# Stick-breaking attention: branch before queries, keys projected in two halves with four units' scores between, last two steps joined

## What was changed

The branch moves from fourth to second place (in the weight stream too). k is projected in two halves of the tokens: first the near half, tokens 0 to 511, for all row tiles (counted by `sb_near_done`), then two row tiles of the far half, then the scores of units 0 to 3, which need only the near half, then the other six row tiles. The crossed keys are evicted in two parts accordingly. Groups 0 and 1 get a step of their own after k, group 2 comes in the step of unit 4, and the last two steps become one. The places in PSUM are the same for all pairs now (`sb_places` goes).

```diff
+EARLY = 4
+STEPS = [((0, 1), None)] + [((2,) if s == EARLY else tuple(turned_groups(s)), s) for s in range(EARLY, N_UNITS)]
+STEPS += [((*turned_groups(N_UNITS), *turned_groups(N_UNITS + 1)), None)]
...
 def sb_turned(k, g):
-    return k.dps[:, 1 - g % 2, 0:HALF]
+    return k.dps[:, g % 2, 0:HALF]
 def sb_sums(k, h):
-    return k.dps[:, 1 - h, HALF:]
+    return k.dps[:, h, HALF:]
...
 # TensorE, one pair
-    dense(k, pe, blk + 1, 1, 0, *part, other_pair, use, "blk_done")
+    pe.wait_ge(k.sem("pool_lo_done"), i + 1)
+    dense(k, pe, blk + 1, 1, 0, lambda t: one(k.ya_hi, i), lambda t: one(k.ya_lo, i), 1, 1, use, "blk_done")
+    dense(k, pe, blk + 2, 0, 0, *part, 0, use + 1, "blk_done")
     pe.wait_ge(k.sem("sb_e_done"), i + 1)
...
-    dense(k, pe, blk + 2, 0, 0, *part, one_pair, use + 1, "blk_done")
-    if before is None:
-        pe.wait_ge(k.sem("pool_lo_done"), POOL_GROUPS)
-    dense(k, pe, blk + 3, 1, 0, lambda t: one(k.ya_hi, i), lambda t: one(k.ya_lo, i), 1, other_pair, use + 1, "blk_done")
+    dense(k, pe, blk + 3, 1, 0, *part, 1, use + 1, "sb_near_done", halves=(0,))
...
+    dense(k, pe, blk + 3, 1, 0, rows(k.h_hi), rows(k.h_lo), 2, 1, use + 1, None, last=False, halves=(1,))
+    pe.wait_ge(k.sem("pair0_out"), use + 3)
     pe.wait_ge(k.sem("sb_k_done"), i + 1)
     pe.wait_ge(k.sem("sb_y_done"), i + 1)
-    for s in range(N_UNITS + 2):
-        groups = turned_groups(s)
-        if 0 in groups:
-            pe.wait_ge(k.sem("pair0_out"), use + 3)
-            pe.wait_ge(k.sem("pair1_out"), use + 3)
+    for u in range(EARLY):
+        scores(u)
+    dense(k, pe, blk + 3, 1, 2, behind(k.h_hi, 2), behind(k.h_lo, 2), KT - 2, 1, use + 1, "blk_done", first=False, halves=(1,))
+    for groups, u in STEPS:
         for g in groups:
             turn(g)
-        if s < N_UNITS:
-            scores(s)
+        if u is not None:
+            scores(u)
         for g in groups:
             values(g)
...
 # VectorE, one pair
+    dve.wait_ge(k.sem("sb_ya_hi_done"), i + 1)
+    v.scalar_tensor_tensor(one(k.ya_lo, i), k.dps[:, 1, :], vec(k, "pool_scale", i), one(k.ya_hi, i).bitcast(F32),
+                           ALU.mult, ALU.subtract).then_inc(k.sem("pair1_out"), 1)
+    dve.wait_ge(k.sem("blk_done"), blk + 3)
+    v.scalar_tensor_tensor(k.sb_q[:, :], k.dps[:, 0, :], HD ** -0.5, k.inv[:, :], ALU.mult, ALU.mult)
...
+    dve.wait_ge(k.sem("sb_near_done"), i + 1)
+    v.tensor_tensor(k.sb_k[:, :], k.dps[:, 1, 0:HALF], k.inv[:, 0:HALF], ALU.mult).then_inc(k.sem("sb_k_done"), 1)
+    def keys_across(lo, hi):
+        for own, across in (HEADS, HEADS[::-1]):
+            ins = v.tensor_tensor(k.sb_kx[across, lo - CROSSED:hi - CROSSED], k.dps[own, 1, lo:hi], k.inv[own, lo:hi], ALU.mult)
+        return ins
+    keys_across(CROSSED, HALF)
     for u in range(N_UNITS):
...
-        if u == 0:
-            keys_across(*HEADS[::-1]).then_inc(k.sem(f"pair{one_pair}_out"), 1)
+        if u == EARLY - 1:
+            dve.wait_ge(k.sem("blk_done"), blk + 4)
+            keys_across(HALF, S).then_inc(k.sem("pair1_out"), 1)
...
 # ScalarE, one pair: the branch's ya_hi ahead of sb_v; the sigmoids of units 0 to 3 ahead of the steps
+    act.wait_ge(k.sem("blk_done"), i * 4 + (BLK["sb"] + 2))
+    a.activation(one(k.ya_hi, i), k.dps[:, 1, :], ACT.Copy, scale=vec(k, "pool_scale", i)).then_inc(k.sem("sb_ya_hi_done"), 1)
     act.wait_ge(k.sem("sb_vtr_done"), i + 1)
...
+    for u in range(EARLY):
+        fail(u)
+    for groups, u in STEPS:
...
 # the weight stream
-        for part in (*projections, branch):
+        for part in (projections[0], branch, *projections[1:]):
             put(part)
```

More of the change, by code:

```diff
@@ L547, in turned_groups @@
     return [g for u in turned_after(s) for g, t in enumerate(TURNS) if t[0] == u]
-assert max(len(turned_groups(s)) for s in range(N_UNITS + 2)) == 2
+EARLY = 4
+STEPS = [((0, 1), None)] + [((2,) if s == EARLY else tuple(turned_groups(s)), s) for s in range(EARLY, N_UNITS)]
+STEPS += [((*turned_groups(N_UNITS), *turned_groups(N_UNITS + 1)), None)]
+assert [g for groups, _ in STEPS for g in groups] == list(range(N_TURNS))
 def sb_z(k, u):
@@ L581, in sb_result_pe @@
     mm.then_inc(k.sem("sb_ot_done"), 1)
-def sb_places(before):
-    return (0, 1) if before is None else (1, 0)
 def sb_pair_pe(k, pe, i, before):
@@ L591, in sb_pair_pe @@
     blk, use = i * 4 + BLK["sb"], i * 2 + TILE["sb"] // 2
-    one_pair, other_pair = sb_places(before)
     part = (rows(k.h_hi), rows(k.h_lo), KT)
-    later = lambda x: lambda t: x[:, t + 4, :]
+    behind = lambda x, n: lambda t: x[:, t + n, :]
     if before is None:
-        dense(k, pe, blk, 0, 0, *part, one_pair, use, "blk_done")
+        dense(k, pe, blk, 0, 0, *part, 0, use, "blk_done")
     else:
-        dense(k, pe, blk, 0, 0, rows(k.h_hi), rows(k.h_lo), 4, one_pair, use, None, last=False)
+        dense(k, pe, blk, 0, 0, rows(k.h_hi), rows(k.h_lo), 4, 0, use, None, last=False)
         sb_result_pe(k, pe, before)
-        dense(k, pe, blk, 0, 4, later(k.h_hi), later(k.h_lo), 4, one_pair, use, "blk_done", first=False)
-    dense(k, pe, blk + 1, 1, 0, *part, other_pair, use, "blk_done")
+        dense(k, pe, blk, 0, 4, behind(k.h_hi, 4), behind(k.h_lo, 4), 4, 0, use, "blk_done", first=False)
+    pe.wait_ge(k.sem("pool_lo_done"), i + 1)
+    dense(k, pe, blk + 1, 1, 0, lambda t: one(k.ya_hi, i), lambda t: one(k.ya_lo, i), 1, 1, use, "blk_done")
+    dense(k, pe, blk + 2, 0, 0, *part, 0, use + 1, "blk_done")
     pe.wait_ge(k.sem("sb_e_done"), i + 1)
@@ L618, in scores @@
         if b >= SMALL and UNITS[u - 1][1] < SMALL:
-            pe.wait_ge(k.sem(f"pair{one_pair}_out"), use + 3)
+            pe.wait_ge(k.sem("pair1_out"), use + 3)
         w = (b + 1) * P
@@ L689, in sb_pair_dve @@
     blk = i * 4 + BLK["sb"]
-    one_pair, other_pair = sb_places(before)
     dve.wait_ge(k.sem("blk_done"), blk + 1)
-    v.tensor_tensor(k.sb_vt[:, :], k.dps[:, one_pair, :], k.inv[:, :], ALU.mult).then_inc(k.sem(f"pair{one_pair}_out"), 1)
-    dve.wait_ge(k.sem(f"pair{one_pair}_out"), i * 2 + (TILE["sb"] // 2 + 2))
+    v.tensor_tensor(k.sb_vt[:, :], k.dps[:, 0, :], k.inv[:, :], ALU.mult).then_inc(k.sem("pair0_out"), 1)
+    dve.wait_ge(k.sem("pair0_out"), i * 2 + (TILE["sb"] // 2 + 2))
     v.tensor_copy(k.sb_e[:, 0:1], k.sb_vt[:, 0:1])
@@ L700, in sb_pair_dve @@
         sb_result_dve(k, dve, before)
-    dve.wait_ge(k.sem("blk_done"), blk + 2)
-    v.scalar_tensor_tensor(k.sb_q[:, :], k.dps[:, other_pair, :], HD ** -0.5, k.inv[:, :], ALU.mult, ALU.mult)
-    for own, across in (HEADS, HEADS[::-1]):
[L704 to L715, removed]
+    dve.wait_ge(k.sem("sb_ya_hi_done"), i + 1)
[3 more added lines that the diff above has]
+    v.scalar_tensor_tensor(k.sb_q[:, :], k.dps[:, 0, :], HD ** -0.5, k.inv[:, :], ALU.mult, ALU.mult)
+    for own, across in (HEADS, HEADS[::-1]):
+        ins = v.scalar_tensor_tensor(k.sb_qx[across, :], k.dps[own, 0, HALF:], HD ** -0.5, k.inv[own, HALF:], ALU.mult, ALU.mult)
+    ins.then_inc(k.sem("pair0_out"), 1)
+    dve.wait_ge(k.sem("sb_near_done"), i + 1)
[5 more added lines that the diff above has]
+    keys_across(CROSSED, HALF)
     for u in range(N_UNITS):
@@ L753, in sb_pair_act @@
         sb_result_act(k, act, before)
+    act.wait_ge(k.sem("blk_done"), i * 4 + (BLK["sb"] + 2))
+    fixed_wait(k, act)
+    a.activation(one(k.ya_hi, i), k.dps[:, 1, :], ACT.Copy, scale=vec(k, "pool_scale", i)).then_inc(k.sem("sb_ya_hi_done"), 1)
     act.wait_ge(k.sem("sb_vtr_done"), i + 1)
@@ L756, in sb_pair_act, with fail @@
                  ACT.Copy).then_inc(k.sem("sb_v_done"), 1)
[L757 to L761, removed]
-            copy(g)
[L763 to L768, removed]
+    def fail(u):
+        act.wait_ge(k.sem("sb_z_done"), i * N_UNITS + (u + 1))
+        if u >= FAILS:
+            act.wait_ge(k.sem("sb_t_done"), i * N_TURNS + (UNIT_END[u - FAILS] + 1))
+        a.activation(sb_fail(k, u), sb_z(k, u), ACT.Sigmoid, scale=-1.0).then_inc(k.sem("sb_f_done"), 1)
+    for u in range(EARLY):
+        fail(u)
+    for groups, u in STEPS:
+        for g in groups:
+            copy(g)
+        if u is not None:
+            fail(u)
+        if u == KT + 2:
             take(0)
```

## What the kernel has to compute

```python
z = einsum('bhqd,bhkd->bhqk', q_i, k) * scale          # scale = 1/8
mask = k_pos < t_pos                                   # strictly causal
log_fail = where(mask, log_sigmoid(-z), 0.0)
suffix = cumsum(log_fail, reverse=True) - log_fail     # keys between s and t
a = where(mask, exp(log_sigmoid(z) + suffix), 0.0)
out = einsum('bhqk,bhkd->bhqd', a, v)
```

## Baseline

| | us |
|---|---|
| median of 3 runs | 2745.37 (2743.77 to 2746.74) |
| the profiled execution: its own time | 2747.61 |
| its span, first to last instruction | 2745.8 |
| PE busy | 2661.1 (97%) |
| DVE busy | 1196.3 (44%) |
| ACT busy | 647.7 (24%) |
| POOL busy | 1172.4 (43%) |

### Profiler output for the unedited kernel

How to read it: one execution, slowest core, us unless ns; L and a number is a source line. 1 busy time by engine, 2 the same in 40 slices (tenths; PEclk the granted TensorE clock), 3 DMA queues, 4 the chain that set the end, 5 groups by cost and what they waited for, 6 DMA issues and landing times.

```text
span 2745.8 us, 51941 instructions
## 1 busy us (share of the span) xinstructions
PE 2661.1 (97%) x21824; PEld 2081.8 (76%) x21824; DVE 1196.3 (44%) x1236; ACT 647.7 (24%) x908; POOL 1172.4 (43%) x1457
## 2 busy tenths in 40 slices
PE   8999999999999999999999989999999999999999
PEld 6666678888888888888888766666677777777777
DVE  7744421124422122212256664443555555553874
ACT  4433320001211001000123334443231212212321
POOL 7433325456555555545585631113322223232570
PEclk9999999999999999999999999999999999999999
DMA  3100001112111111111122200001111111113431
GB/s 132 40 32 32 32 24 46 53 46 107 50 50 46 46 52 47 46 53 46 46 77 85 85 31 16 15 16 60 37 37 52 34 37 44 44 53 118 174 123 62
DMA packets 41084, 152.72 MB, mean 56 GB/s; under 512 B 5600, under 2 KB 6112, under 8 KB 39008
## 3 DMA queue, kind: packets, MB, share of 16 engines
q1 hardware_dynamic: 30240, 106.01, 11.6%
q10 hardware_dynamic: 10688, 44.31, 4.2%
HBM read 129.34 MB, written 20.97 MB: 55 GB/s over the span
## 4 chain that ended last, share of the span: by engine, by line
PE 90%; DVE 4%; ACT 2%; issue 1%; POOL 1%; DMA 1%; ACTq 0%; DVEq 0%; POOLq 0%
PE dps L300 54%; PE dps L317 14%; PE aps L1701 6%; PE aps L1325 3%; PE aps L2493 2%; PE dps L652 2%; PE dps L643 2%; PE dps L1338 1%; PE aps L630 1%; PE dps L1346 1%; ACT mla_pt L1461 1%; PE aps L1603 1%; PE aps L1862 1%; DVE h_lo L362 1%; PE dps L2493 0%
## 5 line engine op out<-in xcount | busy, mean ns | idle before, releaser
L2659 POOL TENSOR_TENSOR w_hi<-w_raw,one 128x256 fp32r<-128x256 f32 x718 | 491.0, 714 | 1491.9 <-PE dps L300 1017.1
L2664 POOL TENSOR_TENSOR w_lo<-w_raw,w_hi 128x256 fp32r<-128x256 f32 x718 | 643.6, 926 | 0.5
L300 PE MATMUL dps<-h_hi,w_hi 128*128 128x512 f32 x1600 | 498.7, 393 | 14.8 <-POOL w_lo L2664 10.7
L300 PE MATMUL dps<-h_lo,w_hi 128*128 128x512 f32 x1600 | 494.4, 390 | 0.0
L300 PE MATMUL dps<-h_hi,w_lo 128*128 128x512 f32 x1600 | 493.9, 390 | 0.0
L300 PEld LDWEIGHTS dps<-h_hi,w_hi 128*128 128x128 f32 x1600 | 299.3, 188 | 81.5 <-POOL w_lo L2664 10.7
L300 PEld LDWEIGHTS dps<-h_lo,w_hi 128*128 128x128 f32 x1600 | 301.2, 188 | 63.0
L300 PEld LDWEIGHTS dps<-h_hi,w_lo 128*128 128x128 f32 x1600 | 301.0, 188 | 63.0
L317 PE MATMUL dps<-h_hi,w_hi 128*128 128x512 f32 x528 | 181.5, 415 | 5.3 <-ACT rw_b L2159 2.5
L317 PE MATMUL dps<-h_lo,w_hi 128*128 128x512 f32 x528 | 177.8, 406 | 3.0 <-ACT rw_lt L2208 2.5
L317 PE MATMUL dps<-h_hi,w_lo 128*128 128x512 f32 x528 | 175.1, 408 | 0.8 <-DVE rw_akt L2071 0.8
(11 more groups left out here) (473 smaller groups left out, 4014.3 us busy)
## 6 DMA issues: line engine op xcount, KB each, us to landing
w_raw<-w_stream SPq DMA_DIRECT2D x192, 512.0 KB, 3.4
gates<-gate_out ACTq DMA_DIRECT2D x16, 512.0 KB, 2.7
gate_ring<-gates ACTq DMA_DIRECT2D x14, 512.0 KB, 4.9
x_again<-x_t ACTq DMA_DIRECT2D x1, 4096.0 KB, 12.5
x_t<-x_res ACTq DMA_DIRECT2D x4, 1024.0 KB, 4.0
x_again<-x_t ACTq DMA_DIRECT2D x4, 1024.0 KB, 7.2
out_t<-row_x SPq DMA_DIRECT2D x16, 256.0 KB, 2.1
back<-branches ACTq DMA_DIRECT2D x7, 512.0 KB, 8.8
```

The source lines that it names most:

```text
L300: mm = k.nc.tensor.matmul(k.dps[0:rows, pair, h * HALF:(h + 1) * HALF], w[:, slot, sub + t, 0:rows], x(t)[:, h * HALF:(h + 1) * HALF], sta ...
L2659: g.tensor_tensor(k.w_hi[:, s, at], k.w_raw[:, s, at], ones, ALU.mult).then_inc(k.sem("w_hi_done"), 1)
L2664: return g.tensor_tensor(k.w_lo[:, s, at], k.w_raw[:, s, at], k.w_hi[:, s, at].bitcast(F32), ALU.subtract)
```

## A guess before measuring

TensorE, busy 2661.1 of 2745.8 us, was taken to set the end, so its idle and low-clock time count. Terms -11.2 - 9.3 + 2.4 + 22.7 + 6.8 - 1.2 + 0.8 = +11.0 us gave 2756.4 us, range 2750 to 2765.

## Measured

Change in run time: +0.44%.

Six runs of the changed kernel have a median of 2757.84 us (2755.91 to 2759.23), six of the kernel before 2745.78 us; the ratio is 1.0044, 95% interval 1.0032 to 1.0056. The change makes the kernel slower by 12 us, where 11.0 were forecast. The profiled execution took 2757.9 us, with a span of 2756.1 us against 2745.8 before.

A forecast was written before the change was run, and what follows sets the result against it.

The forecast's parts named there:

- old gap: TensorE's wait of up to 2.8 us before each pair's first transpose goes: minus 11.2 us in four pairs.
- low clock after the old gap: Start of the attention: 19.4 us at half clock go, at 0.48 us each, minus 9.3 us.
- waits at the new start of the attention: Values of groups 0 and 1 wait for their copies, 0.6 us a pair: plus 2.4 us.
- wait for q's weights: TensorE idles between branch and q for GpSimd's split, 7.6 us then three times 5.03: plus 22.7 us.
- low clock after it: Half clock at the start of q after its wait, 1.7 us lost in each pair: plus 6.8 us.
- last two steps joined: End of each pair: only the last wait for a copy shrinks, by some 0.3 us, minus 1.2 us.
- smaller things: Eight more changes of TensorE between dense and small matmuls, 0.1 us each: plus 0.8 us.
- Rival 1: Before q: the wait for its weights doesn't come, so minus 18.5 us, 2726.9 us; chance 5%.
- rival 2: At q: the wait comes but the clock holds or rises at once, plus 4.2 us, 2749.6 us; chance 8%.
- Rival 3: Clock falls twice, at q and in the small matmuls after k: plus 21.7 us, 2767 us; chance 14%.

The follow-up runs named there:

- experiment 5: Kernel before, with 12 dense matmuls of no use in the 2.8 us gap ahead of each pair's first transpose: 2737.13 us, ratio 0.9965.
- experiment 7: Kernel before with the last two steps joined and nothing else: 2745.40 us against 2746.62, ratio 0.9998.
- Experiments 1 and 2: Changed kernel with the branch after q instead of after v: 2755.72 us; with the branch behind the first scores, v also in halves: 2734.85 us.
- experiment 4: Changed kernel with dense matmuls of no use (27 in the first pair, 21 in the others) while TensorE waits for q's weights: 2751.12 us, ratio 1.0021.
- experiment 6: Changed kernel, but in pairs 2 to 4 VectorE makes sb_e only after GpSimd has split q's weights: 2757.24 us, ratio 1.0042.

## Afterwards

### Why the prediction held

Point by point, in the order of its sum:

| term | forecast, us | measured, us | from |
|---|---|---|---|
| old gap | -11.2 | -11.2 | no wait for sb_kx is left |
| low clock after the old gap | -9.3 | -9.1 (runs: -8.2 to -9.6) | experiment 5: -7.5 in the attention, -1.6 at the start of the next stage |
| waits at the new start of the attention | +2.4 | +1.0 | 0.24 us a pair |
| wait for q's weights | +22.7 | +21.4 | 6.50 + 3 x 4.98 |
| low clock after it | +6.8 | +8.2 | lengths of q, 51.8 us against 4 x 10.88 |
| last two steps joined | -1.2 | -0.3 to -0.4 | 0.91 to 0.84 us of waits a pair, experiment 7 |
| smaller things | +0.8 | +0.3 to +0.4 | what is left of the profile's difference |
| sum | +11.0 | +10.3 | spans of the two profiled executions |
| runs | | +12.1 | ratio 1.0032 to 1.0056 |

The step that was said to decide did: the block that takes v's slot has only the branch's 1.36 us as cover for 6.1 us of split. Experiments 1 and 2 show it from both sides, as the wait moves with the branch and goes when the branch goes behind the scores. That this costs the clock as well, and how much, is shown by experiment 4.

Several sizes were off by about 1 us, in both directions, and that the sum came within 1 us of the profile is partly luck. Too high were the waits for q's weights (by 1.3) and those for the copies (by 1.4); too low was the cost of the low clock behind q's wait (by 1.4), and the joined steps won 0.8 to 0.9 less than forecast.

The first pair's wait was 6.5 us and not 7.6, since the low parts of its split took 4.73 us beside the pooling and not 5.85. The order of VectorE's instructions does not explain it, as it is the same in experiment 4, where they took 5.84. What differs is sb_e, which ran beside them: in the changed kernel it was the longer one. VectorE's time line of the changed kernel, and VectorE's and GpSimd's of experiment 4:

```profile
76.88 1.79 DVE L692 TENSOR_TENSOR sb_e<-sb_vt 128x1023 f32<-128x1023 f32 x1
```

```profile
76.94 1.22 DVE L694 TENSOR_TENSOR sb_e<-sb_vt 128x1023 f32<-128x1023 f32 x1
74.58 5.84 POOL L2671 TENSOR_TENSOR w_lo<-w_raw,w_hi 128x256 fp32r<-128x256 f32 x4
```

What one engine lost the other did not; what decides between the two is not shown.

Of the two waits for copies only the first came, 0.24 us; that `values` of group 1 would wait as long again was wrong, because the two copies ran in 0.73 us together and the second was done when `values` of group 0 was. The joined steps win 0.1 us a pair and not 0.3: the third transpose waits 0.55 us for the first copy, longer than the wait that it replaces. The price of the low clock behind the old gap, 0.48 for each microsecond, was too high (8.0 us lost in the stretches of the earlier trace rows for 19.4 at half clock, 0.41 each); the total is right only because the start of the next stage, which the forecast left out, went to full clock as well.

The profile's own difference is 10.3 us; the runs give 12.1, as the profiled execution of the kernel before was 1.8 us above its median and that of the changed kernel was not. TensorE reaches the transposes of the last result (`sb_result_pe`) 11.9 us later, counted from the end of the first pair's v (374.81 - 71.45 against 362.54 - 71.12), then wins back 1.6 us, because the next stage did not start at half clock as it had before:

```profile
374.81 1.09 PE L583 MATMUL aps<-const,sb_o 128*128 128x128 f32 x8 [0.70 <-ACT sb_o L749]
375.66 0.71 PE L300 MATMUL dps<-h_hi,w_hi 128*128 128x512 f32 x2
376.21 0.62 PE L300 MATMUL dps<-h_lo,w_hi 128*128 128x512 f32 x2
```

In the traces this goes with the old gap: the next stage starts at half clock in the two kernels that keep it unfilled (the kernel before and experiment 7) and at full clock in the seven others; why is not shown. The 7.5 us of the table come from the same traces: from the first pair's first scores to the last result TensorE needs 267.3 us in the kernel before and 260.3 in experiment 5, whose fillers are 0.4 us longer than the waits.

Rival 1 is excluded by the four waits for w_lo, rival 2 by the half clock behind each of them and by experiment 4. Rival 3's double fall did not come: about 3.5 to 4.5 us at half clock at the start of q in the four pairs (2 x 0.14 x 12.67 to 2 x 0.17 x 13.09), and none at the start of the attention.

### What to carry to other kernels

When a block of work is moved in a stream that another engine prepares with a fixed distance, look not at the moved block but at the one that now stands behind it: its preparation starts when the block two places ahead ends, and what is left between is its only cover. The short block did best where a long one covers the preparation on both sides, here behind the scores, 30 us better than behind v once the first pair's late eviction was mended too. A wait of a few microseconds on the matrix engine has two prices, its own length and the low clock behind it, and the second was three quarters of the first or more behind the shorter waits measured here (11.2 and 8 to 10 us) and two fifths behind the longer ones (21.4 and 8.2).

### What was not expected of the hardware

Filling a wait with matmuls of no use makes the kernel faster without touching the wait: 2745.4 to 2737.1 us in the kernel before, 2757.8 to 2751.1 in the changed one. And one low stretch is not like the next: behind the same wait of 3.84 us q took 12.47 us in one pair of experiment 6 and 13.89 in another, against 10.88 at full clock. What decides how long it stays low is not shown.
